# Depthwise convolution as four token phases by 32 channels on TensorE, with half of the late adaLN blocks among the gates

## The edit

All taps go to TensorE. The GLU output is written in four phases (token modulo four) to a small tile `glS`, and 16 DMAs for each of the eight channel groups spread it to `XP`: 4 phases by 32 channels in the partitions, 32 groups. A group is then nine pairs of matmuls with 128x128 block matrices (256 columns of prompt, 32 of the sampled tokens), built by VectorE in one operation. Tokens stand in phase order within a tile, in x, the rotary tables, the masks and the outputs. Fourteen groups are done during the projections and eighteen in the attention units, from the fifth unit on. The normalised convolution is written to `CB` and goes by 32 DMAs to `convT`. v is projected ahead of k. Of the 32 late adaLN blocks 16 stay in the attention units and 16 (with the four rows of gate2) follow the branch products.

```diff
+NG = 32
+CONV_GLU = {("glu", 4): (0, 1), ("glu", 5): (2, 3), ("glu", 6): (4, 5), ("glu", 7): (6, 7), "k": (8,), "v": (9,),
+            ("q", 0): (10,), ("q", 1): (11,), ("q", 2): (12,), ("q", 3): (13,)}
...
-    late = rows(2) + [("ada", v, 0) for v in (3, 4)] + [("row", 2, 3)] + [("ada", v, b) for b in range(1, 8) for v in (3, 4)] + rows(5) + [("row", 5, 3)]
-    conv = [("conv", i8, c, h) for i8 in CORD for c in range(3) for h in range(4)]
...
+    late = adaln((2,), range(8)) + [("ada", 3, 0), ("row", 2, 3), ("ada", 4, 0)] + adaln((3, 4), range(1, 4))
+    conv = [("conv", g) for g in range(14, NG)]
+    steps = []
     nl, nc = len(late), len(conv)
+    for n in range(4):
+        steps.append(late[nl * n // 36:nl * (n + 1) // 36])
     for n in range(32):
-        steps.append(conv[nc * n // 32:nc * (n + 1) // 32] + late[nl * n // 32:nl * (n + 1) // 32])
...
+        steps.append(conv[nc * n // 32:nc * (n + 1) // 32] + late[nl * (n + 4) // 36:nl * (n + 5) // 36])
...
+BEHIND = adaln((3, 4), range(4, 8)) + adaln((5,), range(8)) + [("row", 5, 3)]
...
         out.append(("br", j))
         if j + 3 < 16:
             out.append(("gate", j + 3))
+        if j < 15:
+            out += BEHIND[len(BEHIND) * j // 15:len(BEHIND) * (j + 1) // 15]
...
             ident_in.up(e.dma_start(out=identb[:], in_=identd), "ident")
+            wt_in.up(e.dma_start(out=wt[:], in_=wdwd.rearrange("p (g w) -> p g w", w=36)))
+            wt_in.up(e.dma_start(out=ids[:], in_=idsd), "all")
             for key in ORDER:
...
+                if i8 >= 2:
+                    sp.wait_ge(xp_in[i8 % 2], i8 - 2)
+                for q in range(4):
+                    for h in range(4):
+                        xp_in[i8 % 2].up(e.dma_start(out=XP[32 * q:32 * q + 32, 4 * i8 + h, 128:424], in_=glS[i8 % 2][32 * h:32 * h + 32, q, :]), i8)
+                gf_out[i8 % 2].up(e.dma_start(out=cnew[i8], in_=gf[i8 % 2][:, 128:384]), i8)
...
+            rows_out(0)
+            for b in range(2):
+                sp.wait_ge(act_done, ("silu", 16 * b + 15))
+                for q in range(4):
+                    for h in range(4):
+                        cb_out.up(e.dma_start(out=convT[32 * h:32 * h + 32, 4 * b:4 * b + 4, q, :],
+                                              in_=CB[32 * q:32 * q + 32, 16 * b:16 * b + 16, :].rearrange("p (i h) n -> p i h n", h=4)[:, :, h, :]), "all")
+            rows_out(1)
...
+            def conv(g, among=ALL):
+                u = ("conv", g)
+                p = ps[take(u, among)]
+                pe.wait_ge(state_in, "all")
+                pe.wait_ge(xp_in[g // 4 % 2], g // 4)
+                pe.wait_ge(dve_done, ("blk", g))
+                for m in range(9):
+                    lhsT = blk[g % 3][:, 4 * m:4 * m + 4, :]
+                    e.matmul(p[:, 0:256], lhsT=lhsT, rhs=XP[:, g, 160 + m:416 + m], start=(m == 0), stop=(m == 8), skip_group_check=True)
+                    ins = e.matmul(p[:, 256:288], lhsT=lhsT, rhs=XP[:, g, 16 * m:16 * m + 32], start=False, stop=(m == 8), skip_group_check=True)
+                pe_done.up(ins, u)
...
-                pe.wait_ge(dve_done, ("diag", i8, h // 2))
-                npc = 384 if c < 2 else 256
-                c0 = CH[c][0] - 126
-                for w in range(8 * h, min(31, 8 * h + 8)):
-                    ins = e.matmul(p[:, 0:npc], lhsT=diag[:, w, :], rhs=gluT[:, i8, c0 + w:c0 + w + npc], start=(w == 0), stop=(w == 30),
-                                   skip_group_check=True)
-                    if c == 2:
-                        ins = e.matmul(p[:, 256:384], lhsT=diag[:, w, :], rhs=gs[:, i8, w * 16:w * 16 + 128], start=False, stop=(w == 30),
-                                       skip_group_check=True)
-                pe_done.up(ins, (*u, h))
...
+                        u = ("br", j, c, 0)
+                        group(ps[take(u)][:, 0:384], [(r[:, j % 2, kc, :], qT[:, kc, c * 384:(c + 1) * 384]) for kc in range(8)], u)
+                        pe.wait_ge(cb_out, "all")
+                        u = ("br", j, c, 1)
+                        group(ps[take(u)][:, 0:384].rearrange("p (t q r) -> p t q r", t=3, q=4),
+                              [(r[:, j % 2, 8 + kc, :], convT[:, kc, :, c * 96:(c + 1) * 96].rearrange("p q (t r) -> p t q r", t=3)) for kc in range(8)], u)
...
+                    if j < 2:
+                        for g in range(16 * j, 16 * j + 16):
+                            act.wait_ge(dve_done, ("cnorm", g // 4))
+                            act.go(e.activation(out=CB[:, g, :], in_=Y[:, g, :], func=AF.Silu, bias=cvT[:, g, 2:3], scale=cvT[:, g, 1:2]), ("silu", g))
...
+            def block(g):
+
+                if g >= 3:
+                    dve.wait_ge(pe_done, ("conv", g - 3))
+                dve.go(e.tensor_tensor(out=blk[g % 3][:], in0=ids[:].unsqueeze(1).to_broadcast([128, 36, 32]),
+                                       in1=wt[:, g, :].unsqueeze(2).to_broadcast([128, 36, 32]), op=ALU.mult), ("blk", g))
+
+            def sums(g):
+                dve.wait_ge(act_done, ("sq", g))
...
+                    dve.step(e.tensor_tensor(out=ysum[:], in0=ysum[:], in1=Y[:, g, :], op=ALU.add))
+                    dve.go(e.tensor_tensor(out=ysq[:], in0=ysq[:], in1=sq[g % 2][:], op=ALU.add), ("sum", g))
...
-            taps = [(i8, w) for i8 in range(2) for w in range(31)]
...
+            for i8 in range(8):
+                y = Y[:, 4 * i8:4 * i8 + 4, :]
+                dve.step(e.tensor_tensor(out=y, in0=y, in1=cm[:].unsqueeze(1).to_broadcast([128, 4, 288]), op=ALU.subtract))
+                dve.step(e.tensor_tensor(out=y, in0=y, in1=cr[:].unsqueeze(1).to_broadcast([128, 4, 288]), op=ALU.mult), ("cnorm", i8))
+            dve.wait_ge(cb_out, "all")
```

More of the change, by code:

```diff
@@ L47, with adaln @@
 GIDX = {(i, c): k for k, (i, c) in enumerate([x[1:] for x in glu_order() if x[0] == "glu"])}
[L50 to L70 removed]
+NG = 32
+CONV_GLU = {("glu", 4): (0, 1), ("glu", 5): (2, 3), ("glu", 6): (4, 5), ("glu", 7): (6, 7), "k": (8,), "v": (9,),
+            ("q", 0): (10,), ("q", 1): (11,), ("q", 2): (12,), ("q", 3): (13,)}
+def adaln(vs, bs):
+    out = []
+    for b in bs:
+        for v in vs:
+            out.append(("ada", v, b))
+            if v in (2, 5) and b > 2 and b % 2 == 1:
+                out.append(("row", v, b // 2 - 1))
+    return out
+def pieces():
+    late = adaln((2,), range(8)) + [("ada", 3, 0), ("row", 2, 3), ("ada", 4, 0)] + adaln((3, 4), range(1, 4))
+    conv = [("conv", g) for g in range(14, NG)]
+    steps = []
     nl, nc = len(late), len(conv)
+    for n in range(4):
+        steps.append(late[nl * n // 36:nl * (n + 1) // 36])
     for n in range(32):
[L73 to L81 removed]
+        steps.append(conv[nc * n // 32:nc * (n + 1) // 32] + late[nl * (n + 4) // 36:nl * (n + 5) // 36])
+    return steps
+PIECES = pieces()
+BEHIND = adaln((3, 4), range(4, 8)) + adaln((5,), range(8)) + [("row", 5, 3)]
 def gate_order():
@@ L105, in ring_order @@
     out = out[:14] + [("glu", 1)] + out[14:]
-    out += [("glu", i) for i in range(2, 8)] + [("k",), ("v",)] + [("q", i) for i in range(4)]
-    for step in [PRE_A, PRE_B] + PIECES:
+    out += [("glu", i) for i in range(2, 8)] + [("v",), ("k",)] + [("q", i) for i in range(4)]
+    for step in PIECES:
         out += [p for p in step if p[0] == "ada"]
-    for kind, j in gate_order():
+    for kind, j, *b in gate_order():
         if kind == "gate":
             out.append(("gate", j))
-        elif j % 2 == 0:
+        elif kind == "br" and j % 2 == 0:
             out.append(("brw", j // 2))
+        elif kind == "ada":
+            out.append(("ada", j, b[0]))
     out += [("wo", k) for k in (3, 6, 7)]
@@ L249, in emit @@
         const_in, ident_in, mask_in, rope_in = landed("const_in"), landed("ident_in"), landed("mask_in"), landed("rope_in")
-        state_in, cache_in = landed("state_in"), landed("cache_in")
+        state_in, cache_in, wt_in = landed("state_in"), landed("cache_in"), landed("wt_in")
+        xp_in, cb_out = [landed(f"xp{i}_in") for i in range(2)], landed("cb_out")
         xs_in = [landed(f"xs{i}_in") for i in range(2)]
@@ L286, in emit @@
         identb = small("identb", [128, 128], BF16)
-        onesf = small("onesf", [128, 128])
+        onesq = small("onesq", [128, 128])
         csT = small("csT", [128, 16, 17], BF16)
         tW2 = place("tW2", [128, 1024], F32, cur[0])
+        rowq = place("rowq", [17, 512], F32, cur[0])
         mod1 = small("mod1", [128, 2, 16, 17])
@@ L294, in emit @@
         identf = small("identf", [128, 128])
-        wdwT = small("wdwT", [128, 8, 31])
-        cvT = small("cvT", [128, 8, 3])
+        wt = small("wt", [128, NG, 36], BF16)
+        ids = small("ids", [128, 32], BF16)
+        cvT = small("cvT", [128, NG, 3])
         sink = small("sink", [128, 5, 4])
@@ L342, in emit @@
         msn = place("msn", [128, 16, 128], BF16, YO + 32768)
[L343 to L346, removed]
```

(175 more changed lines are left out.)

191 lines of the change are left out of this document (77 added, 114 removed).

## The program it belongs to

```python
mod = silu(c) @ w_ada + b_ada                       # adaLN: six vectors of 2048 for each sequence
u = layer_norm(x) * (1 + scale1) + shift1
q, k, v, glu_a, glu_b, gate_a, gate_b = split(u @ w_in)
attn = sliding-window attention (window 128, rotary q and k, learned sinks)
glu = glu_a * sigmoid(glu_b)                        # 1024 channels
conv = silu(layer_norm(depthwise(concat(conv_prev, glu), width 31) + b_dw) * cn_gain + cn_bias)
mix = (sigmoid(gate_a) * (attn @ w_br_attn) + sigmoid(gate_b) * (conv @ w_br_conv)) @ w_out
x = layer_norm(alpha * x + gate1 * mix)
u2 = layer_norm(x) * (1 + scale2) + shift2
x = layer_norm(alpha * x + gate2 * ((silu(u2 @ w_gate) * (u2 @ w_up)) @ w_down))
```

## The kernel as it stood

| | us |
|---|---|
| time, median of 3 runs (2215.21 to 2216.14) | 2215.43 |
| span of the profiled execution, slowest core (cores 2203.4 to 2211.9) | 2211.9 |
| TensorE busy | 2018.0 (91%) |
| TensorE weight loads | 1183.1 (53%) |
| VectorE busy | 888.6 (40%) |
| ScalarE busy | 420.7 (19%) |
| GpSimd busy | 91.2 (4%) |

### Profiler output for the unedited kernel

One profiled execution on the slowest core, in us unless ns is written; L12 is line 12 of the kernel. 1 busy time (PEld: TensorE's weight loads), 2 busy tenths in 40 slices (PEclk: granted clock), 3 DMA queues, 4 the chain that ended last, 5 costly groups with the idle time before them and its releaser, 6 DMA issues.

```text
span 2211.9 us, 34269 instructions; the slowest of 8 cores (2203.4 to 2211.9 us)
## 1 busy us (share of the span) xinstructions
PE 2018.0 (91%) x14196; PEld 1183.1 (53%) x14196; DVE 888.6 (40%) x1606; ACT 420.7 (19%) x749; POOL 91.2 (4%) x171
## 2 busy tenths in 40 slices
PE   1249999888889999999999999999999999999997
PEld 1225566656655666664445666544666654566543
DVE  1453989567646212125882111243111124211178
ACT  1211000345535111111563000000000000000012
POOL 0001000000000000000000000000000000000000
PEclk9989999989999999999999999999999999999999
DMA  9995843869942447339335655343485323544422
GB/s 178 205 192 83 143 84 58 136 106 167 171 80 58 74 81 132 58 63 223 134 129 108 127 136 131 77 76 60 75 138 97 73 48 68 91 82 77 86 105 114
DMA packets 36264, 238.96 MB, mean 108 GB/s; under 512 B 4904, under 2 KB 7464, under 8 KB 8496
## 3 DMA queue, kind: packets, MB, share of 16 engines
q0 software_dynamic: 24944, 171.60, 45.7%
q1 hardware_dynamic: 11168, 65.17, 9.2%
HBM read 388.02 MB, written 25.70 MB: 187 GB/s over the span
## 4 chain that ended last, share of the span: by engine, by line
PE 74%; DVE 12%; DMA 9%; issue 4%; ACT 2%; DVEq 0%; POOL 0%; ACTq 0%; SPq 0%; POOLq 0%
PE quad L558 56%; PE quad L645 7%; PE quad L742 3%; DMA ring<-wa 3%; PE quad L825 2%; DMA xs<-xin 2%; DVE tW L1332 1%; DMA modD<-rowq 1%; PE quad L568 1%; DVE XR L1450 1%; DMA woR<-wo 1%; PE quad L610 1%; DVE tmp L1441 1%; ACT mergedT L1027 1%; DMA bias<-lngb 1%
## 5 line engine op out<-in xcount | busy, mean ns | idle before, releaser
L558 PE MATMUL quad<-mergedT,ring 128*128 128x384 bf16 x4224 | 689.2, 327 | 7.4 <-ACT mergedT L1027 6.0
L558 PEld LDWEIGHTS quad<-mergedT,ring 128*128 128x128 bf16 x4224 | 413.6, 98 | 282.3 <-issue 10.0
L558 PE MATMUL quad<-uT,ring 128*128 128x384 bf16 x1536 | 254.2, 328 | 0.0
L558 PE MATMUL quad<-ring,hT 128*128 128x512 bf16 x1152 | 249.0, 379 | 0.0
L558 PEld LDWEIGHTS quad<-uT,ring 128*128 128x128 bf16 x1536 | 151.0, 98 | 101.0 <-issue 2.5
L645 PE MATMUL quad<-uT,ring 128*128 128x384 bf16 (+2 forms) x1152 | 192.2, 330 | 0.0
L558 PEld LDWEIGHTS quad<-ring,hT 128*128 128x128 bf16 x1152 | 112.7, 98 | 135.7
L1411 DVE TENSOR_TENSOR hT<-quad,tA 128x384 bf16<-128x384 f32 x66 | 36.8, 558 | 306.3 <-PE quad L558 299.6
L1411 DVE TENSOR_TENSOR hT<-quad,tB 128x384 bf16<-128x384 f32 x66 | 36.8, 557 | 298.1 <-PE quad L558 298.1
L645 PEld LDWEIGHTS quad<-uT,ring 128*128 128x128 bf16 x1152 | 112.7, 98 | 79.1
L568 PE MATMUL quad<-csT,ring 128*128 128x17 bf16 x1536 | 46.6, 172 | 117.6 <-ACT uT L912 74.8
(11 more groups left out here) (193 smaller groups left out, 1892.8 us busy)
## 6 DMA issues: line engine op xcount, KB each, us to landing
ring<-w POOLq DMA_DIRECT2D x75, 1024.0 KB, 10.7
ring<-wa POOLq DMA_DIRECT2D x48, 1024.0 KB, 16.5
ring<-wgt POOLq DMA_DIRECT2D x16, 1024.0 KB, 10.8
xs<-xin SPq DMA_DIRECT2D x10, 1024.0 KB, 15.4
XS<-xin SPq DMA_DIRECT2D x9, 1024.0 KB, 5.1
x1D<-XS SPq DMA_DIRECT2D x9, 1024.0 KB, 4.1
XR<-x1D SPq DMA_DIRECT2D x9, 1024.0 KB, 7.3
ring<-wbr POOLq DMA_DIRECT2D x8, 1024.0 KB, 9.5
```

Of the source, the lines that this page charges most:

```text
L558: ins = e.matmul(out, lhsT=lhsT, rhs=rhs, start=(i == 0), stop=(i == len(pairs) - 1))
```

## Forecast, written ahead of the run

TensorE was taken to bound the kernel, with holes only in attention. Attention -58, projections +17, gates +19, opening +3 and convolution stall +6 sum to -13 us, so 2202 us; range 2188 to 2218.

## On the chip

Run time went up by 4.5%.

| | before | after |
|---|---|---|
| time, median of 5 runs, us | 2216.06 | 2314.09 |
| ratio after / before, 95% interval | | 1.0448 (1.0428 to 1.0468) |
| span of the profiled execution, slowest core | 2211.9 | 2311.5 |
| granted TensorE clock, cores | 0.979 to 0.989 | 0.948 to 0.954 |
| TensorE busy | 2018.0 | 2006.3 |

What follows compares the result with a forecast made beforehand.

Steps and rivals of the forecast that it cites:

- Sixteen adaLN blocks and four row transposes among the gates: 19 us: In the gates: 16 adaLN blocks at 1.0 us each and four row transposes add 19 us on TensorE.
- Attention gains 58 us, 4.9 to 5.0 us a unit: In attention: with most tap work gone from TensorE, units take 4.9 to 5.0 us, 178 us instead of 236.
- The idea that TensorE would stop being the bound: In attention: the chain of scores, maximum, exponentials and next scores takes over from TensorE as the limit.
- TensorE's own time was put at 3.5 us a unit: In attention: TensorE would need about 3.5 us for each unit after the change.
- the floor of 4.5 us: In attention: scores follow scores after 4.51 us in one unit, released when ScalarE's exponentials end; taken as the chain's minimum.
- Fourteen groups in the projections: 17 us: In the projections: 14 convolution groups, all on TensorE, add 17 us; taps leaving VectorE bring nothing there.
- The tap weights ahead of the first loads: 3 us: In the DMA-bound opening: 0.6 MB of tap weights ahead of the first loads costs about 3 us.
- The convolution's way through 32 transfers: a stall of 6 us: Before the first branch product: 32 small DMAs bring the normalised convolution later than three gates' 48 us, stalling 6 us.
- The rival that the prediction named: Attention units stay at 5.5 us and small transfers stall the first branch by 15 us: 2229 us; chance of slower 0.18.

## Review

### Why the prediction was wrong

The prediction said 2202 us, a gain of 13 us; measured were 2314.09 us. The main cause is that 16 adaLN blocks were moved out of attention to stand among the gates: their weight loads upset the order in which the ring of buffers is refilled. By the profiled spans, the kernel takes 2211.9 us before the change, 2246.8 us with the new convolution and all blocks left in attention, and 2311.5 us with the move as well. So about 65 of the 100 us come with the move and 35 with the new convolution, which was forecast to pay and does not. The prediction summed five terms.

*Sixteen adaLN blocks and four row transposes among the gates: 19 us.* This step failed and is the main cause. The work was sized rightly (15.1 us for the blocks, 4.0 us for the transposes), but the step priced TensorE's work alone and never asked when the loads for it are issued. The ring has four slots, filled in the order of use. Each block is used for 1 us and takes a slot and a 1 MB load like a gate that lasts 16 us, so the look-ahead of four items shrinks, while branch weights keep their slot through two branch products. Three loads could be issued only when TensorE already needed them, and it stood 11.2, 9.2 and 10.1 us for them, 30.5 us of 42.9 us in all. Against the same kernel with all blocks in attention, the move made the gates 84.2 us longer (480.7 against 396.5 us). In that are the 19.1 us of work; the 42.9 us of waits for ring loads; 12.7 us more ahead of w_out (14.2 against 1.5 us), where VectorE sat through the transfer of a row with the last merged tiles behind it; and 12 us in which the same gate and branch matmuls ran partly at 1.2 GHz (409.6 against 397.2 us busy). Put on the old convolution alone, the move made the gates 85.7 us longer, attention 16.1 us shorter and the kernel 2282.3 us, 3.2% slower. A buffer of their own for the blocks took the load waits from 42.9 to 18.1 us.

*Attention gains 58 us, 4.9 to 5.0 us a unit.* It gained 28.6 us, half of that, and a unit takes 6.0 us. The idea that TensorE would stop being the bound was right: it is busy 148 of 215 us. The size was wrong twice. The gain was counted from the mean of 6.6 us a unit, but before the change a unit of the prompt took 5.9 us from scores to scores (434.4 to 616.6 us for 31 of them) and takes 5.6 us after it (451.3 to 626.2 us); 15.7 of the 28.6 us come from the four sampled units ahead of them, which carried 27.7 us of taps before and carry no convolution now. TensorE's own time was put at 3.5 us a unit, where the rows used give 3.0 us at most ((204.8 - 102.3 + 22 - 16) / 36); it is 4.1 us, at the lower clock. And the floor of 4.5 us, read from one unit, is not reached. VectorE builds a block (1.35 us) and adds two sums ahead of the next maximum; without the building attention lost another 13.2 us. With TensorE idle a third of the time its granted clock in the stage is 0.77, where it was 0.94, so that the scores and transposes in the loop take longer; how much of the miss the clock is was not measured by itself. Nor is the gain the convolution's alone. With all adaLN blocks back, attention takes 242.7 us against 243.7 us before; the move without the new convolution gained 16.1 us.

*Fourteen groups in the projections: 17 us.* The groups cost that (TensorE busy 229.31 instead of 211.18 us), but the stage grew by 35.1 us. The term put the waits at nothing. On the profiled core TensorE waited once for 14.3 us: VectorE, which also writes the GLU output, stood behind the 16 small transfers of an earlier channel group, whose last one took 35.78 us from issue to landing, beside the loads of caches and weights. Three of the eight cores of that execution had this wait at 14.0 to 14.3 us and five at 6.4 to 7.4 us; with the blocks back in attention the profiled core had 6.2 us and the stage 240.4 us, 26.0 us more than before. Another 5.9 us are at the turn to attention, where the last sums and one more block stand ahead of the copy of the sampled queries.

*The tap weights ahead of the first loads: 3 us.* The opening was 2.5 us shorter instead; this cost did not show.

*The convolution's way through 32 transfers: a stall of 6 us.* The stall was there and larger, 13.1 us. The sum had the data in place 54 us after the first gate began; it took 62 us. The last SiLU ended after 49 us, then sixteen issues took 11 us and the landing 2 us more. With the issues split between two queues the wait was 15.1 us, against 14.8 us in the same kernel with one queue: the transfers then landed later.

The rival that the prediction named, units of 5.5 us and a stall of 15 us at the first branch, came near at the stall (13.1 us) and in the units of the prompt (5.6 us), not over all units (6.0 us), and gave 2229 us (its own terms add up to 2231 us). Of the 84 to 86 us that the adaLN move costs in the gates, both sums held only the 19 us of work. The new convolution without that move is 2.0% slower than the kernel before (95% interval 1.35% to 2.57%): the projections take 26 us more and the gates 13 us more, and attention gives nothing back.

### What to carry to other kernels

A ring of buffers filled in order looks ahead by items, not by time: before short items that need full-size loads are put between long ones, list for each load which release lets it be issued and how long after that its data are due. Price filler work by the stage and not by its own length: the same 19 us of blocks and transposes were worth 16.1 us of attention under the old convolution and 27.6 us under the new one, and cost 84 to 86 us among the gates, where TensorE had no holes. Count a gain from the units that it touches and not from the mean of the stage. Price a change of layout by its transfers at the place where they are due, under the other traffic of that moment.

### What the chip showed that was not expected

- A hole of 10 us in a stream of dense matmuls costs more than itself: the next sixteen 384-column matmuls started 315 to 320 ns apart instead of 163 ns, at a granted clock of 0.50 instead of 1.00.
- 128 transfers of 18.5 KB inside SBUF took 6.2 us at the median from issue to landing, and one group's last took 35.78 us beside bulk loads. The Trainium skill ("DMA: Bandwidth & Descriptors", section "Measured (HBM→SBUF, 128 partitions, SWDGE, issued from GpSimd)") calls transfers under 64 KB descriptor-dominated, for loads from HBM issued by GpSimd. The transfers here stay inside SBUF and are issued by SyncE, and they point the same way: they need more than half of the 9.1 us that the ring's 1 MB loads of `w` take at the median.
- The row of 34 KB written to DRAM at 1096.06 us, some 20 us behind the issue of five loads of w_out and with the DMA engines fully busy (share 1.03 from 1096 to 1112 us), took 15.57 us and held up three merged tiles and the start of the next stage; with the gate2 rows earlier in the gates the wait there was 1.7 us.
